# Gathering the convolution's kept rows in one buffer, with one store per layer

## What was changed

The copies of all 24 tiles go to slots of their own in one buffer of 24 x 27 elements a partition, in a part of `t_a` that is not in use then. The store of each tile is left out, with ACT's wait for a free side and for its own copies. One store per layer is issued after the last SSD step, ahead of the load of the pooling history on the same queue. Two new waits protect the buffer: ACT before the first tile of the second layer, and DVE late in the mix stage, where `first_lo` reuses the place. The output has the same layout.

```diff
-        cso = sb("cso", [P, 2, CKEEP])
...
+        cso = Carve(flat(t_a)[:, 2 * T:]).take(NXBC, CKEEP)
...
-            def silu_xbc(L, c, dst, pair, side, bank, more=True):
+            def silu_xbc(L, c, dst, bank, more=True):
...
                 act.wait_ge(xp_in, L * NXBC + c + 1)
-                act.wait_ge(cso_free[side], L * (NXBC // 2 * 16) + pair * 16 + 16)
-                act.activation(seqs(cso[:, side, 0:SEQS * HIST], HIST), seqs(xp[:, 0:CP], CSTRIDE)[:, :, STEPS:CSTRIDE], ACT.Copy)
-                act.activation(cso[:, side, SEQS * HIST:CKEEP], xp[:, CW - HIST:CW], ACT.Copy).then_inc(cso_done, 1)
-                act.wait_ge(cso_done, L * NXBC + c + 1)
-                act.dma_start(conv_out[L * NXBC + c, :, :], cso[:, side, :]).then_inc(cso_free[side], 16)
+                kept = cso[:, bass.ds(c, 1), :].rearrange("p c k -> p (c k)")
+                act.activation(seqs(kept[:, 0:SEQS * HIST], HIST), seqs(xp[:, 0:CP], CSTRIDE)[:, :, STEPS:CSTRIDE], ACT.Copy)
+                act.activation(kept[:, SEQS * HIST:CKEEP], xp[:, CW - HIST:CW], ACT.Copy).then_inc(cso_done, 1)
                 bias = par[:, L, bass.ds(G_CB + c, 1)]
                 act.wait_ge(cv_in, L * NXBC + c + 1)
...
                 act.wait_ge(s_hist, (L + 1) * 16)
+                if L:
+                    act.wait_ge(cso_free, L * 16)
                 history(L, 0)
...
+                act.wait_ge(cso_done, (L + 1) * NXBC)
+                act.dma_start(conv_out[L * NXBC:(L + 1) * NXBC, :, :].rearrange("c p k -> p c k"), cso[:, :, :]).then_inc(cso_free, 16)
                 act.dma_start(ph, pst_in[L, :, :, :]).then_inc(s_ph, 16)
...
                     if k == KD - 1:
+                        dve.wait_ge(cso_free, 16 * (L + 1))
                         for i in range(2):
```

More of the change, by code:

```diff
@@ L344, in build @@
         cso_done = sem("conv_rows_staged")
-        cso_free = [sem(f"conv_rows_stored{i}") for i in range(2)]
+        cso_free = sem("conv_rows_stored")
         pso_done = sem("pool_rows_staged")
@@ L594, in evict_ys, with ssd_step @@
                 act.activation(ysb[:, :], kb[2][:, 0:P], ACT.Copy).then_inc(ys_done, 1)
-            def ssd_step(L, t, q, pair, rows, last, g_next=None):
+            def ssd_step(L, t, q, rows, last, g_next=None):
                 if not last:
@@ L601, in ssd_step @@
                     exp_l(L, t + 1, 1 - q)
-                    silu_xbc(L, 2 * N_GROUPS + t + 1, xs[:, 1 - q, :], pair, 1 - q, XS_BANK, rows)
+                    silu_xbc(L, 2 * N_GROUPS + t + 1, xs[:, 1 - q, :], XS_BANK, rows)
                 z = z_at(t, last)
@@ L676, in _ @@
                         head_rows(L, 0)
-                    silu_xbc(L, c, bc[:, c, :], c // 2, c % 2, (1 + c) % RING)
+                    silu_xbc(L, c, bc[:, c, :], (1 + c) % RING)
                     if c in (N_GROUPS, N_GROUPS + 1):
@@ L685, in _ @@
                 evict_cb(L, 3)
-                silu_xbc(L, 2 * N_GROUPS, xs[:, 0, :], N_GROUPS, 0, XS_BANK)
+                silu_xbc(L, 2 * N_GROUPS, xs[:, 0, :], XS_BANK)
                 exp_l(L, 0, 0)
@@ L691, in _ @@
                     for j in range(TILES_PER_GROUP):
-                        ssd_step(L, TILES_PER_GROUP * g + j, j % 2, TILES_PER_GROUP // 2 * g + N_GROUPS + (j + 1) // 2, True, False,
+                        ssd_step(L, TILES_PER_GROUP * g + j, j % 2, True, False,
                                  g + 1 if j == TILES_PER_GROUP - 1 else None)
                 for j in range(TILES_PER_GROUP):
-                    ssd_step(L, KI - TILES_PER_GROUP + j, j % 2, (KI - TILES_PER_GROUP) // 2 + N_GROUPS + (j + 1) // 2,
+                    ssd_step(L, KI - TILES_PER_GROUP + j, j % 2,
                              j < TILES_PER_GROUP - 2, j == TILES_PER_GROUP - 1)
+                act.wait_ge(cso_done, (L + 1) * NXBC)
+                act.dma_start(conv_out[L * NXBC:(L + 1) * NXBC, :, :].rearrange("c p k -> p c k"), cso[:, :, :]).then_inc(cso_free, 16)
                 act.dma_start(ph, pst_in[L, :, :, :]).then_inc(s_ph, 16)
@@ L752, in _ @@
             act.wait_ge(s_out, 16 * KD)
-            for side in range(2):
-                act.wait_ge(cso_free[side], 16 * (DEPTH * NXBC // 2 + 1))
+            act.wait_ge(cso_free, 16 * DEPTH)
             act.wait_ge(pso_free, 16 * DEPTH)
@@ L762, in _ @@
             dve.sem_inc(s_hfree, 1)
-            for side in range(2):
-                dve.sem_inc(cso_free[side], 16)
             dve.sem_inc(so_free, 16)
```

## What the kernel has to compute

```python
CONV_K, CONV_DIM = 4, 2048 + 2 * 4 * 128       # 3072 channels
def mixer(h, ssm0, conv0, pool0, ...):
    proj = h @ w_in
    z, xbc, dt_raw, u, g_ssd, g_pool = split(proj)
    full = concatenate([conv0, xbc], axis=1)
    xbc = silu(depthwise_causal_conv(full, conv_w, conv_b))
    new_conv = full[:, -(CONV_K - 1):]          # the kept rows
    y, new_ssm = ssd_scan(xs, dt, a_neg, bm, cm, ssm0, front, chunk)
    y = rmsnorm((y + d_skip * xs) * silu(z), ssd_norm)
    pooled, new_pool = multiscale_pool(u, pool0, ...)
    merged = sigmoid(g_ssd) * (y @ w_ssd_branch) + sigmoid(g_pool) * (pooled @ w_pool_branch)
    return merged @ w_out, new_ssm, new_conv, new_pool
```

## Where the time went without the edit

| quantity | before |
|---|---|
| time, median of three runs | 2012.42 us |
| the profiled execution: its time, its span | 2010.52 us, 2008.7 us |
| PE busy | 1955.9 us, 97% |
| ACT / DVE / POOL busy | 956.8 / 924.9 / 1241.2 us |
| mean busy share of the DMA engines | about 0.4 in every slice |
| store of kept rows: count, size, time to landing | 48, 13.5 KB, 2.4 us |
| load of the pooling history: count, size, time to landing | 2, 480 KB, 4.6 us |

### Its profile

The page is one execution under the profiler, slowest core; times in us unless marked ns, Lnnn a source line. Parts: engine busy times, 40 slices in busy tenths (PEclk is TensorE's granted clock), DMA queues, the critical chain, the costliest instruction groups (busy, mean ns, idle before and its releaser), DMA issues.

```text
span 2008.7 us, 39692 instructions
## 1 busy us (share of the span) xinstructions
PE 1955.9 (97%) x13704; PEld 1908.3 (95%) x13704; DVE 924.9 (46%) x1843; ACT 956.8 (48%) x1586; POOL 1241.2 (62%) x555
## 2 busy tenths in 40 slices
PE   7999999999999999999999999999999999999998
PEld 6999989999899998999989999899998999989997
DVE  4222058888636325221052210678886463353412
ACT  4433357777533444333344333577774334444432
POOL 6667754555566666667766677535555667666675
PEclk9999999999999999999999999999998999999999
DMA  4444433445444343444434444334444444434443
GB/s 177 143 146 152 157 107 119 166 171 171 156 154 147 137 147 112 139 142 153 156 115 138 144 155 156 105 122 163 172 172 154 147 147 139 154 105 148 152 165 115
DMA packets 88219, 292.26 MB, mean 145 GB/s; under 512 B 16848, under 2 KB 17872, under 8 KB 88144
## 3 DMA queue, kind: packets, MB, share of 16 engines
q1 hardware_dynamic: 68544, 249.13, 37.2%
q10 hardware_dynamic: 19600, 42.15, 5.9%
HBM read 269.29 MB, written 21.95 MB: 145 GB/s over the span
## 4 chain that ended last, share of the span: by engine, by line
PE 86%; DVE 6%; ACT 3%; POOL 1%; DVEq 1%; issue 1%; DMA 1%; ACTq 0%; SPq 0%; POOLq 0%
PE gb L1163 25%; PE gb L1167 25%; PE gb L1166 25%; PE kb L1371 2%; POOL wlo L390 1%; DVE alo L807 1%; DVE gb L884 1%; ACT ahi L500 1%; PE kb L1335 1%; PE kb L1327 1%; PE kb L1360 1%; PE kb L1353 1%; DVE x L829 1%; PE kb L1305 1%; PE gb L1293 1%
## 5 line engine op out<-in xcount | busy, mean ns | idle before, releaser
L390 POOL TENSOR_TENSOR wlo<-wraw,whi 128x1024 fp32r<-128x1024 f32 x474 | 1139.8, 2405 | 688.0 <-ACT whi L467 649.7
L1163 PE MATMUL gb<-ahi,whi 128*128 128x336 f32 (+1 forms) x2256 | 719.5, 319 | 13.6 <-ACT bc L562 4.8
L1167 PE MATMUL gb<-ahi,wlo 128*128 128x336 f32 (+1 forms) x2256 | 714.9, 317 | 0.0
L1166 PE MATMUL gb<-alo,whi 128*128 128x336 f32 (+1 forms) x2256 | 714.0, 316 | 0.0
L467 ACT ACTIVATE whi<-wraw 128x1024 fp32r<-128x1024 f32 x469 | 489.4, 1052 | 189.7 <-PE gb L1163 146.1
L1163 PEld LDWEIGHTS gb<-ahi,whi 128*128 128x128 f32 x2256 | 427.0, 189 | 18.8 <-POOL wlo L390 8.3
L1166 PEld LDWEIGHTS gb<-alo,whi 128*128 128x128 f32 x2256 | 427.4, 189 | 0.0
L1167 PEld LDWEIGHTS gb<-ahi,wlo 128*128 128x128 f32 x2256 | 425.8, 189 | 0.0
L1163 PE MATMUL gb<-bhi,whi 128*128 128x336 f32 (+1 forms) x1240 | 391.0, 315 | 1.1 <-DVE blo L1117 0.7
L1167 PE MATMUL gb<-bhi,wlo 128*128 128x336 f32 (+1 forms) x1240 | 388.9, 314 | 0.0
L1166 PE MATMUL gb<-blo,whi 128*128 128x336 f32 (+1 forms) x1240 | 388.9, 314 | 0.0
(11 more groups left out here) (206 smaller groups left out, 2012.4 us busy)
## 6 DMA issues: line engine op xcount, KB each, us to landing
wraw<-wts SPq DMA_DIRECT2D x474, 512.0 KB, 3.2
ssm_o<-tail ACTq DMA_DIRECT2D x32, 576.0 KB, 4.0
st<-ssm_in ACTq DMA_DIRECT2D x32, 512.0 KB, 3.3
x<-x_in ACTq DMA_DIRECT2D x2, 672.0 KB, 5.1
pool_o<-tail ACTq DMA_DIRECT2D x2, 540.0 KB, 4.7
y<-fo ACTq DMA_DIRECT2D x4, 256.0 KB, 2.2
tail<-pst_in ACTq DMA_DIRECT2D x2, 480.0 KB, 4.6
conv_o<-cso ACTq DMA_DIRECT2D x48, 13.5 KB, 2.4
```

The lines of the kernel that those rows point to most:

```text
L390: pool.tensor_tensor(wlo[:, s, :], wraw[:, s, :], whi[:, s, :].bitcast(F32), ALU.subtract).then_inc(w_lo, 1)
L1163: ins = pe.matmul(gb[bank][:, 0:n], whi[:, slot, w], xh, start=first and j == 0, stop=False)
L1166: pe.matmul(gb[bank][:, 0:n], whi[:, slot, w], xl, start=False, stop=False)
L1167: ins = pe.matmul(gb[bank][:, 0:n], wlo[:, slot, w], xh, start=False, stop=last and j == tiles - 1)
```

## On the chip

Run time stayed within half a per cent, up by 0.24%.

With the change the kernel takes 2015.87 us (median of 13 runs, 2014.93 to 2019.48), where the kernel before takes 2011.43 us in the same comparison (13 runs). The ratio is 1.0024, with a 95% interval of 1.0016 to 1.0032: slower by 3 to 6 us. The profiled execution has a span of 2013.4 us, 4.7 us more than before.

A forecast was written before the change was run, and what follows sets the result against it. The tensor engine was taken as the bound, busy for 97% of the span. From 2012.4 us, 3 us of gain came off and 8.4 us of stall were added: 2018 us, range 2009 to 2027.

The forecast's parts named there:

- That chain: End of each layer's SSD stage: store delays the pooling history, hence first bank and inverse root, stalling the tensor engine; 8.4 us for two layers.
- The delay of the history: Load of the pooling history behind the store's 3,072 runs: estimated 8 us later, anywhere between 2.4 and 24 us.
- The slack: Between the history's arrival and the tensor engine's need of the inverse root: 3.8 us of lateness costs nothing.
- the 0.7 us counted: Two waits between the history's arrival and the inverse root, which lateness could absorb: 0.7 us.
- the 3.1 us that were counted: Inverse root done at 544.72, needed by the tensor engine at 547.83: 3.1 us of room.
- 4.2 us of stall each: Tensor engine's stall per layer: 8 us of history delay less 3.8 us, 8.4 us for two layers.
- The gain on the scalar engine: Shorter convolution path: at most 5.2 us off the tensor engine's waits, taken as 3 us since vector-engine sums release some.
- the 0.86 us a tile: Removed 48 times on the scalar engine: DMA issue of 0.34 us plus 0.52 us waiting for staged rows.
- the six waits of the tensor engine: Waits for the convolution's last activations, 6.3 us in all; at most 0.86 us off each, 5.2 us together.
- The strongest way to the other side: Short runs stream fast, the history lands in time, only 3 us of gain remain: 2009.5 us; chance of faster 0.20.
- the scalar engine, held for 3.6 us at the load's issue: Rival from a follow-up, at the history load's issue: held-back weight splits keep the time at 2014 to 2016 us; no chance given.
- the burst of short runs crowds the weight loads: Rival from a follow-up, after SSD: crowded DMA engines or held-back weights keep 2015 us or more; no chance given.

## Looking back

### Why the prediction was right, and where its terms were off

**The main cause.** The change puts one store of 3,072 runs of 108 bytes on the scalar engine's DMA queue, right ahead of the load of the pooling history. The store took 12.0 us to land, the load behind it 11.8 us in place of 4.6 us. The vector engine waits for that load before it takes the inverse root which the tensor engine spreads in the mix stage, so the tensor engine stood still ahead of that spread, 2.7 us in the first layer and 2.4 us in the second. With the two issues exchanged the ratio to the kernel before was 0.9998 (0.9989 to 1.0007), with the change 1.0024 (1.0016 to 1.0032). That chain was forecast, and its direction was right: 2018 us against 2015.87 us measured.

**The delay of the history, forecast as 8 us.** It measured that. From the last SSD tile's high part (its scalar-engine activation starts at 534.17 before, 533.08 after) to the history's arrival it is 540.66 - 534.17 = 6.5 us before and 547.75 - 533.08 = 14.7 us after: 8.2 us later, and 7.8 us in the second layer. The line of the kernel before that this starts from:

```profile
534.17 0.54 ACT L618 ACTIVATE bhi<-gb,par 128x336 fp32r<-128x336 f32 x1 [2.57 <-DVE gb L954]
```

The estimate stood between wide bounds, though (2.4 to 24 us, from stores of 128 runs each, the upper one at 1 us a store, which stands in no row), and that a choice between them was hit is luck as much as reading; 12.0 us come to 0.5 us for 128 runs. What made it slow was that the runs are many and short: the same bytes in 128 runs of 2,592 bytes landed in 3.6 us, and the time went back to that of before (ratio 0.9995, 0.9986 to 1.0004). The Trainium skill, "DMA: Bandwidth & Descriptors", section "Specifications", asks for transfers of at least 512 B for the full rate; this case agrees with the direction, 12.0 us against 3.6 us for the same 324 KB.

**The slack, forecast as 3.8 us.** This is the time by which the history could be late before the tensor engine waits. It was larger, 5.2 us. Of the 8.2 us, the inverse root came only 6.1 us later, since the stretch from arrival to inverse root shrank by 2.1 us and not by the 0.7 us counted: besides two waits, one copy of the vector engine took 1.76 us before and 0.22 us after. Timeline of the kernel before (start us, us):

```profile
541.45 1.76 DVE L1077 COPY tail<-tail 128x120 f32<-128x120 f32 x1
```

GpSimd was at work on a weight part just then (540.69 to 543.14); that this is what stretched the copy was not tried. Between the inverse root and the spread lay the 3.1 us that were counted. So the spread came 8.2 - 2.1 - 3.1 = 3.0 us later in the first layer, and 2.3 us later in the second, where 4.2 us of stall each had been forecast: this term of the sum was mis-sized, 5.3 us in place of 8.4 us. The idle times of 2.7 and 2.4 us differ from that by what the tensor engine had reached the spread later (0.3 us) or earlier (0.2 us). The second layer after the change:

```profile
1549.94 0.83 DVE L1072 COPY tail<-tail 128x120 f32<-128x120 f32 x1 [11.71 <-DMA tail<-pst_in]
...
1552.19 0.50 PE L1206 MATMUL kb<-con,rtok 80*128 80x80 f32 x3 [2.45 <-DVE rtok L785]
```

**What the sum left out: the clock.** In the first layer the granted clock stood at 1.00 while the tensor engine waited, fell after the gap to 0.62 and 0.53 for 550 to 554 us, that is mostly to its lower level of 1.2 GHz, and was 1.00 again from 554 us. The stage's third bank, the first that is read behind the spread, was then read 4.6 us later than before, counted from the last SSD tile (551.98 - 534.17 us before, 555.53 - 533.08 us after), 1.6 us more than the spread's delay. In the second layer, after a gap of 2.4 us, the clock stayed at 1.00, and the bank was read 2.3 us later, the spread's delay alone. One profile shows this; how often the clock falls at this place is open.

**The gain on the scalar engine, forecast as 3 us.** There is none that can be measured. With the store left out altogether the kernel ran at 0.9997 of the time before (0.9988 to 1.0006), at most 2.4 us faster. The step that failed was to turn the 0.86 us a tile that the scalar engine was said to save into shorter waits of the tensor engine, and the 0.86 us were themselves too much: they add the store's issue, 0.34 us, to 0.52 us of waiting for the staged rows, but that wait is idle time which holds the issue already. One tile before, whose copies end at 318.45, and after:

```profile
318.48 0.34 ACTq L556 DMA_DIRECT2D conv_o<-cso  x1
318.85 1.28 ACT L559 ACT_TABLE_LOAD   x1 [0.40 <-ACT cso L554]
```

```profile
317.92 1.28 ACT L557 ACT_TABLE_LOAD   x1
```

So a tile saves about 0.5 us in the mean (0.4 us here), and the six waits of the tensor engine on this path 3.1 us at the most, where 5.2 us had been counted. What became of it is in the traces. At some tiles the issue lay inside a gap in which the scalar engine waited for the vector engine's sum in any case; one such tile before and after, its gap 1.15 us with the issue and without it:

```profile
311.44 0.34 ACTq L556 DMA_DIRECT2D conv_o<-cso  x1
312.56 0.31 ACT L559 ACTIVATE bc<-gb,par 128x64 f32<-128x64 f32 x1 [1.15 <-DVE gb L884]
```

```profile
312.02 0.32 ACT L557 ACTIVATE bc<-gb,par 128x64 f32<-128x64 f32 x1 [1.15 <-DVE gb L883]
```

At the other tiles, most of them in the SSD steps, the 15.7 us are gone and the SiLU does come earlier, but the scalar engine then waits for the tensor engine, at its next copy of that engine's sums (us in total, times, longest us; before, then after, and the same 20.1 us with the store left out):

```profile
ACT ysb L594 <- PE kb L1353: 7.3, 26, 0.6
```

```profile
ACT ysb L592 <- PE kb L1353: 20.1, 26, 0.9
```

That is 12.8 us more of waiting, against the 15.7 us that are gone. From 340 to 526 us, in most of the first layer's SSD steps, neither profile shows a wait of the tensor engine that could have shrunk. At the tile behind the exponentials the vector engine's wait for the next history fell from 1.30 to 0.92 us, once in the layer. The tensor engine's waits for the convolution's activations were 6.5 us before and 6.6 us after.

**The sum.** The spread's delays of 3.0 and 2.3 us and 1.6 us of slow clock make 6.9 us in the one pair of profiles, whose spans differ by 4.7 us; the other stretches ran 2.2 us faster, 0.6 us of it ahead of the first convolution tile, where nothing was changed. Where the rest comes from is not shown; single executions of the kernel before lie between 2009.22 and 2014.69 us. The timed difference is 0.24%, 4.8 us. The forecast of 8.4 - 3 = 5.4 us was near that because a stall taken too long and a gain that was not there stood against each other, which is luck.

**The rivals.** The strongest way to the other side was forecast as short runs that stream so fast that the history lands within its slack; they took 12.0 us, and it did not. That the scalar engine, held for 3.6 us at the load's issue, brought the loss by splitting weights late is ruled out: with the inverse root taken ahead of the wait for the history, it was held for 3.96 us, the history came as late as with the change, and the ratio was 0.9997 (0.9988 to 1.0006), with 0.6 us of waiting for a split weight in one layer. That the burst of short runs crowds the weight loads is ruled out as a cause of a measurable loss too: issued behind the history it landed in 13.5 us, and the ratio was 0.9998.

### What to carry to other kernels

Joining many small stores into one does not make the runs longer: the profiles count 16,848 packets under 512 B before the change, 16,112 after it and 9,968 with the long runs. Count the contiguous runs on the side of the output, and lay the output out so that they are long (here 12.0 us became 3.6 us). Before a long DMA is put on a queue, look at what is issued next there and who waits for it; a transfer that an engine needs goes first, and a store that nobody waits for goes last. A saving on an engine that then waits for another was worth nothing here, so read what ended its wait before putting it into the sum. Idle time ahead of an instruction can hold the issue of a DMA, so read the timeline before adding the two.

### What the runs showed of the hardware that was not expected

The issue of a DMA can hold its engine for long: behind the store of 3,072 runs the issue of the next load took 3.61 us on the scalar engine, behind the store of the same bytes in 128 runs 0.86 us, and in the kernel before 0.65 us. The Trainium skill, "DMA: Bandwidth & Descriptors", section "Issuing engines are not separate DMA queues", calls the time a sequencer spends on initiating a DMA usually small relative to the DMA itself. The 0.65 us, of 4.6 us to landing, agree with that; the 3.61 us, of 11.8 us, are nearly a third of it.

With short runs the DMA engines are counted busy far beyond their bytes. From 530 to 550 us, with the short runs and with the long ones, the profiles' tables by stretch end in the DMA share and the GB/s:

```profile
530.00:550.00 20.00, 16.62 (x98) 15.95 (x99) 5.99 (x17) 7.50 (x11) 9.81 (x5) 0.83 0.89 152
```

```profile
530.00:550.00 20.00, 18.41 (x112) 17.75 (x113) 12.06 (x25) 9.69 (x13) 12.76 (x6) 0.83 0.45 152
```

At the same 152 GB/s the engines are counted busy for 0.89 of the time in one and 0.45 in the other. The store is issued at 535.08 in the first and at 537.27 in the second; over the 12 us from its issue the figures are 1.18 at 148 GB/s and 0.65 at 221 GB/s.
